# One layer of a streaming encoder on eight cores: the slabs of the attention's output projection cut another way, and the order of the stream written anew

## The chip, the cores and the metric

The kernel runs on the 8 NeuronCores of one Trainium2 chip, one program with different data on each. The metric is the device time of the slowest core, in microseconds. A core has TensorE (PE; PEld are its weight loads), VectorE (DVE), ScalarE (ACT), GpSimd (POOL) and SyncE (SP), which here issues nearly all transfers, and 16 DMA engines.

## The reference, cut to what matters

```python
h = rms_norm(x, attn_norm);  z = h @ w_in            # q_lat, kv_lat, k_rope, g_mla, u_lru, g_lru, m_mla, m_lru
y_mla = mla_branch(...)      # latent attention of 16 heads; ends with (o * silu(g_mla)) @ w_o_mla
y_lru = rglru_branch(...)    # convolution, gates, scan; ends with (h * silu(g_lru)) @ w_o_lru
merged = sigmoid(m_mla) * y_mla + sigmoid(m_lru) * y_lru
x = x + merged @ w_out
x = x + (p @ w_ple) * sigmoid(rms_norm(x, ple_norm) @ w_ple_gate)
return rms_norm(x, final_norm)
```

There are 512 tokens, a width of 2048, and one layer, all float32. Each core makes the output of 64 tokens of its own; for the recurrence and the keys it works through all tokens up to its own.

## The kernel before, in words

All weights are streamed through each core once, in 205 pieces called slabs. A slab is at most 128 partitions by 2048 float32 (1 MB); those named u are half as wide and those named gate an eighth. `ORDER` (L69) lists them by hand: `o_mla.3` is slab 3 of the attention's output projection, `u5.1` slab 1 of pair 5 of the recurrence. A slab's place in this list, from 0 to 204, is called its position here.

Each slab goes through the same four steps. SP issues its load into a place of a ring (L406 to L422). ScalarE copies it, rounded, as its high part (`split`, L442, instruction at L451). VectorE subtracts that from it for the low part (`low`, L748, instruction at L756). TensorE multiplies the high and the low part (all its products are at L1187, `mm`) and counts the slab as used. A slab of a projection with the core's own tokens (`project`, L1237) is 8 products of 512 columns. The slabs of wk and wv, which take the queries and the values into and out of the latent space, are 32 products of 128 columns each.

The raw slabs have a ring of 7 places, from position 159 on (`first_wide`, L212, set by the entry "sp wide") 13 places, as memory of the attention comes free. The low parts lie beside them. The high parts have a ring of 5 places (`HI_COLS`, L59): for wide slabs the high part of position s waits until TensorE has used position s - 5 (L446).

All other work is hung onto this stream. `PAIR_WORK` and `OTHER_WORK` (L97, L111) give each piece of each engine a slab and a distance: "dve gated 1": (("wv", 1, 0), 7) is done by VectorE after the low part of the slab seven positions behind wv1.0. ScalarE does its pieces after its high part, TensorE ahead of the slab. Each engine works in the order of these positions, so a piece that waits holds up all slabs behind it on its engine.

The end of the list runs so. The o_lru slabs (positions 133 to 152) are mixed with wk and wv of the two halves of the heads, 8 heads each. For each half: scores, softmax, "pe turn probs" (the probabilities are transposed), "pe latent" (probabilities times latents, accumulated over 11 us of products), "act latent" and "dve latent" (the result is split into a high and a low part, `ohl`, L927), the wv slabs, and "gated" (the values times their gate, split into `ostat`, L935 to L940). Then follow o_mla, ple, out and ple_gate.

The slabs of o_mla, out and ple_gate are `HALVED` (L357): slabs 0 to 7 hold two blocks of 128 rows and the first 1024 columns, 8 to 15 the other columns. TensorE so completes the first half of the columns at slab 7. These are folded and merged ("evacuate o_mla 0": L472 on ScalarE, L798, L1147, L1148 on VectorE), transposed ("pe turn o_mla 0") and split ("take o_mla 0", L1152), while the second half is streamed. The first half of the heads is enough for slabs 0 to 3; slab 4 needs the second half too (L1414). The slab ple.0 needs banks that VectorE frees after "gated 1" (`A_BEFORE`, L374), out.0 those that it frees after "evacuate ple", and out.0 needs the first "take o_mla".

The order, quoted where the attention ends:

```python
o_lru.11 o_lru.12 o_lru.13 o_lru.14 o_lru.15 wv1.0 o_mla.0 wv1.1 o_mla.1 o_mla.2 ple.0 o_mla.3 o_mla.4 o_mla.5 o_mla.6
o_mla.7 o_mla.8 o_mla.9 o_mla.10 o_mla.11 o_mla.12 ple.1 o_mla.13 o_mla.14 o_mla.15 out.0 out.1 out.2 out.3 out.4
```

Here wv1.0 is position 153, o_mla.0 154, wv1.1 155, o_mla.3 159 and o_mla.15 172.

Of the kernel before, what the change touches and what calls it, by code (L numbers as in the profile page):

```python
# [1525 lines left out]
```

## Time and profile before

| | us |
|---|---|
| median of 2 runs | 766.73 (764.95 to 768.51) |
| the profiled execution | 767.91 |
| its span on the slowest core, core 1 | 766.1 |
| spans of the other cores | 751.2 to 764.6 |
| core 1: TensorE busy | 680.1 (89%) |
| core 1: VectorE busy | 618.2 (81%) |
| core 1: ScalarE busy | 530.9 (69%) |

The span runs from the first to the last instruction of a core; the execution's own time is 1.8 us longer. Times in the rows are microseconds from the start of the span, mean durations nanoseconds. The granted clock (PEclk) is given as a share: 1.00 is TensorE's 2.4 GHz, 0.50 is 1.2 GHz. In brackets a timeline shows how long the engine had been idle before the row and what ended it.

### The profile page before, as it was taken

The page shows a single profiled execution, that of the slowest core. Times are in us where ns is not written, and L with a number is a line of the kernel's source. Part 1 is how long each engine was busy: PE and PEld are TensorE (multiplying, and loading weights), DVE is VectorE, ACT ScalarE, POOL GpSimd, SP SyncE. Part 2 cuts the span into 40 slices and gives each one's busy share as a digit, 9 for nine tenths or more (in the row PEclk, how much of TensorE's full clock was granted, in tenths as well). Part 3 has the DMA queues.
Part 4 walks back from the last instruction along what each step waited for, and adds up shares of the span by engine and source line. Part 5 has one row for each costly group of instructions (what it writes and reads, how often), then busy time and mean ns, then how long its engine had stood idle before and what let it go on. Part 6 is the DMA issues. An engine that isn't in the chain of part 4 may idle for free.

```text
span 766.1 us, 7689 instructions; the slowest of 8 cores (751.2 to 766.1 us)
## 1 busy us (share of the span) xinstructions
PE 680.1 (89%) x2956; PEld 543.3 (71%) x2956; DVE 618.2 (81%) x581; ACT 530.9 (69%) x481; POOL 1.4 (0%) x6
## 2 busy tenths in 40 slices
...
GB/s 260 339 116 239 157 258 236 307 190 274 154 245 252 243 258 118 280 201 226 338 192 231 276 227 323 59 110 220 217 348 202 298 305 314 347 344 349 329 293 27
DMA packets 32229, 185.88 MB, mean 243 GB/s; under 512 B 3840, under 2 KB 6272, under 8 KB 13248
## 3 DMA queue, kind: packets, MB, share of 16 engines
...
q8 instruction: 23, 0.38, 0.2%
...
q14 instruction: 14, 0.11, 0.1%
...
## 4 chain that ended last, share of the span: by engine, by line
PE 55%; DVE 31%; ACT 7%; DMA 4%; issue 2%; SPq 1%; DVEq 0%; ACTq 0%
PE ps L1187 54%; DVE wlo L756 14%; DVE more_lo L756 6%; DMA raw<-in_slab_u 3%; ACT whi L451 2%; DVE xraw L950 1%; DVE zt L798 1%; DVE h L947 1%; DMA raw<-in_slab_g_lru 1%; SPq L406 1%; DVE ptl L920 1%; DVE xc L813 1%; DVE prob L900 1%; ACT rr L518 0%; DVE kvraw L1094 0%
## 5 line engine op out<-in xcount | busy, mean ns | idle before, releaser
L756 DVE TENSOR_TENSOR wlo<-raw,whi 128x2048 fp32r<-128x2048 f32 (+2 forms) x182 | 335.8, 1889 | 35.5 <-ACT whi L451 29.3
L451 ACT ACTIVATE whi<-raw 128x2048 fp32r<-128x2048 f32 (+2 forms) x182 | 280.4, 1586 | 43.4 <-PE ps L1187 29.9
L1187 PE MATMUL ps<-h,whi 128*128 128x512 f32 x672 | 213.3, 403 | 3.2 <-DVE h L947 3.2
L1187 PEld LDWEIGHTS ps<-h,whi 128*128 128x128 f32 x672 | 128.0, 192 | 36.3 <-issue 5.8
L1187 PE MATMUL ps<-h,wlo 128*128 128x512 f32 x320 | 127.9, 400 | 0.0
L1187 PE MATMUL ps<-whi,h 128*128 128x512 f32 x272 | 78.3, 402 | 7.5 <-DVE wlo L756 7.2
L1187 PE MATMUL ps<-wlo,h 128*128 128x512 f32 x272 | 77.2, 398 | 0.0
L1187 PEld LDWEIGHTS ps<-h,wlo 128*128 128x128 f32 x320 | 61.1, 191 | 15.1
L1187 PEld LDWEIGHTS ps<-whi,h 128*128 128x128 f32 x272 | 50.1, 188 | 24.1 <-DVE wlo L756 12.6
L1187 PEld LDWEIGHTS ps<-wlo,h 128*128 128x128 f32 x272 | 51.5, 189 | 12.4
L756 DVE TENSOR_TENSOR more_lo<-more_raw,whi 128x2048 fp32r<-128x2048 f32 x22 | 49.0, 2285 | 0.4
L451 ACT ACTIVATE whi<-more_raw 128x2048 fp32r<-128x2048 f32 x22 | 41.1, 1906 | 2.7 <-PE ps L1187 1.4
L813 DVE SCALAR_TENSOR_TENSOR xc<-ps,vec,xc 128x511 f32<-128x511 f32 (+2 forms) x48 | 35.9, 748 | 2.7 <-ACT xc L491 1.0
L1187 PE MATMUL ps<-whi,x1stat 128*128 128x512 f32 x64 | 23.6, 454 | 7.1 <-DVE wlo L756 3.3
L1187 PE MATMUL ps<-whi,mstat 128*128 128x512 f32 x64 | 22.6, 436 | 6.7 <-DVEq L1154 4.0
L1187 PE MATMUL ps<-qn,whi 128*128 128x128 f32 x64 | 20.6, 347 | 5.0 <-issue 5.0
L1187 PE MATMUL ps<-whi,ostat 128*128 128x512 f32 x64 | 22.6, 437 | 0.5 <-DVE wlo L756 0.3
L1187 PE MATMUL ps<-ones,fold 128*128 128x1 f32 x32 | 7.4, 354 | 17.3 <-DVE fold L983 17.3
L503 ACT ACTIVATE rr<-ps,vec 128x512 f32<-128x512 f32 x16 | 10.9, 684 | 16.8 <-PE ps L1187 16.8
L1187 PEld LDWEIGHTS ps<-whi,x1stat 128*128 128x128 f32 x64 | 12.6, 210 | 13.6 <-DVE wlo L756 6.4
L1187 PEld LDWEIGHTS ps<-qn,whi 128*128 128x128 f32 x64 | 16.7, 262 | 6.2 <-issue 6.2
L1187 PEld LDWEIGHTS ps<-whi,mstat 128*128 128x128 f32 x64 | 12.0, 202 | 12.3 <-issue 4.4
...
## 6 DMA issues: line engine op xcount, KB each, us to landing
...
```

The source lines that it names most:

```text
L406: sp.dma_start(xraw[:, 2 * n:2 * n + 2], xt[:, 2 * n:2 * n + 2]).then_inc(x_landed[n], 16)
L451: act.activation(high_of(s, 0, widths[s]), loaded(s, 0, widths[s]), ACT.Copy).then_inc(hi_ready, 1)
L503: act.activation(rr[:, t], ps[:, bank], ACT.Sigmoid, bias=vec[:, V_BRG + c:V_BRG + c + 1]).then_inc(ri_ready, 1)
L756: dve.tensor_tensor(low_of(s, 0, widths[s]), loaded(s, 0, widths[s]), high_of(s, 0, widths[s]).bitcast(F32), ALU.subtract).then_inc(lo_rea ...
L798: step(dve.tensor_tensor(here, banks_of(name, e, e, g0, g1), here, ALU.add))
L813: step(dve.scalar_tensor_tensor(xc[:, t, late:], u[:, 0:S - late], vec[:, col:col + 1], xc[:, t, late:], ALU.mult, ALU.add))
L900: dve.tensor_scalar(prob[:, n], prob[:, n], smx[:, 2, n:n + 1], None, ALU.mult).then_inc(p_ready, 1)
L920: step(dve.tensor_tensor(ptl[:], ps[:, 0:4], pth[:].bitcast(F32), ALU.subtract))
L947: dve.tensor_tensor(h2[:, :, k, 1], by_tile(xraw[:, k]), h2[:, :, k, 0].bitcast(F32), ALU.subtract).then_inc(h_lo, 1)
L950: dve.scalar_tensor_tensor(xraw[:, k], xraw[:, k], vec[:, V_ATTN + k:V_ATTN + k + 1], ps[:, 6], ALU.mult, ALU.mult).then_inc(h_ready, 1)
L1187: return pe.matmul(o, l, r, start=start, stop=stop, skip_group_check=True)
```

## The change

The slabs of o_mla hold one block of 128 rows and all 2048 columns, as those of o_lru do. TensorE runs over them block by block, so that all columns are complete at o_mla.15 only, and the second half of the heads is needed at o_mla.8 (`KD // 2` in place of `KD // 4`). The folds are still done in two pieces (`IN_PIECES`), now both behind o_mla.15. The host lays the weights out to match. The order of the stream and nearly all distances are written anew. Now o_mla.0 is position 153, wv1.0 154, wv1.1 155, o_mla.4 159, o_mla.8 163, o_mla.15 170, ple.0 171, ple.1 172 and out.0 173. The gated values of the second half come at 163 on VectorE (160 before).

```diff
-u0.0 q.0 u0.1 u0.2 u0.3 q.1 q.2 q.3 u1.0 u1.1 u1.2 g_lru.0 gate0.0 g_lru.1 g_lru.2 gate0.1 g_lru.3 u1.3 g_lru.4 u2.0
-g_lru.5 g_lru.6 u2.1 g_lru.7 u2.2 g_lru.8 gate1.0 g_lru.9 gate1.1 g_lru.10 u2.3 g_lru.11 g_lru.12 g_lru.13 g_lru.14
-g_lru.15 u3.0 u3.1 gate2.0 u3.2 gate2.1 nope.0 nope.1 nope.2 nope.3 u3.3 u4.0 u4.1 gate3.0 rope.0 rope.1 u4.2 m_lru.0
-gate3.1 m_lru.1 m_lru.2 u4.3 u5.0 m_lru.3 m_lru.4 m_lru.5 m_lru.6 u5.1 m_lru.7 gate4.0 m_lru.8 m_lru.9 gate4.1
-m_lru.10 u5.2 m_lru.11 m_lru.12 u5.3 m_lru.13 m_lru.14 m_lru.15 u6.0 u6.1 u6.2 m_mla.0 m_mla.1 gate5.0 m_mla.2 m_mla.3
-gate5.1 u6.3 u7.0 m_mla.4 m_mla.5 m_mla.6 u7.1 u7.2 m_mla.7 gate6.0 gate6.1 m_mla.8 u7.3 m_mla.9 m_mla.10 m_mla.11
-m_mla.12 m_mla.13 m_mla.14 u8.0 m_mla.15 u8.1 u8.2 gate7.0 g_mla.0 gate7.1 g_mla.1 u8.3 g_mla.2 u9.0 u9.1 u9.2 g_mla.3
-g_mla.4 g_mla.5 g_mla.6 g_mla.7 kr.0 u9.3 g_mla.8 g_mla.9 g_mla.10 g_mla.11 g_mla.12 g_mla.13 g_mla.14 g_mla.15 wk0.0
-wk0.1 o_lru.0 o_lru.1 o_lru.2 o_lru.3 o_lru.4 o_lru.5 o_lru.6 wv0.0 wv0.1 o_lru.7 wk1.0 o_lru.8 o_lru.9 wk1.1 o_lru.10
-o_lru.11 o_lru.12 o_lru.13 o_lru.14 o_lru.15 wv1.0 o_mla.0 wv1.1 o_mla.1 o_mla.2 ple.0 o_mla.3 o_mla.4 o_mla.5 o_mla.6
-o_mla.7 o_mla.8 o_mla.9 o_mla.10 o_mla.11 o_mla.12 ple.1 o_mla.13 o_mla.14 o_mla.15 out.0 out.1 out.2 out.3 out.4
...
+u0.0 q.0 u0.1 u0.2 u0.3 q.1 q.2 q.3 u1.0 u1.1 gate0.0 u1.2 g_lru.0 g_lru.1 g_lru.2 gate0.1 g_lru.3 g_lru.4 u1.3
+g_lru.5 g_lru.6 u2.0 u2.1 u2.2 gate1.0 g_lru.7 gate1.1 g_lru.8 g_lru.9 u2.3 g_lru.10 g_lru.11 g_lru.12 g_lru.13 u3.0
+g_lru.14 g_lru.15 u3.1 gate2.0 u3.2 gate2.1 nope.0 nope.1 nope.2 nope.3 u3.3 u4.0 u4.1 rope.0 rope.1 u4.2 gate3.0
+m_lru.0 gate3.1 m_lru.1 u4.3 m_lru.2 m_lru.3 m_lru.4 u5.0 m_lru.5 m_lru.6 u5.1 m_lru.7 gate4.0 m_lru.8 m_lru.9 gate4.1
+m_lru.10 m_lru.11 u5.2 m_lru.12 u5.3 m_lru.13 m_lru.14 u6.0 m_lru.15 u6.1 u6.2 m_mla.0 m_mla.1 m_mla.2 gate5.0 m_mla.3
+gate5.1 m_mla.4 m_mla.5 u6.3 u7.0 m_mla.6 u7.1 u7.2 m_mla.7 gate6.0 m_mla.8 m_mla.9 gate6.1 u7.3 m_mla.10 m_mla.11
+m_mla.12 u8.0 m_mla.13 m_mla.14 m_mla.15 u8.1 u8.2 gate7.0 g_mla.0 gate7.1 g_mla.1 u8.3 g_mla.2 u9.0 g_mla.3 u9.1
+g_mla.4 g_mla.5 g_mla.6 u9.2 kr.0 g_mla.7 u9.3 g_mla.8 g_mla.9 g_mla.10 g_mla.11 g_mla.12 g_mla.13 g_mla.14 g_mla.15
+wk0.0 wk0.1 o_lru.0 o_lru.1 o_lru.2 o_lru.3 o_lru.4 o_lru.5 o_lru.6 wv0.0 wv0.1 o_lru.7 wk1.0 o_lru.8 o_lru.9 wk1.1
+o_lru.10 o_lru.11 o_lru.12 o_lru.13 o_lru.14 o_lru.15 o_mla.0 wv1.0 wv1.1 o_mla.1 o_mla.2 o_mla.3 o_mla.4 o_mla.5
+o_mla.6 o_mla.7 o_mla.8 o_mla.9 o_mla.10 o_mla.11 o_mla.12 o_mla.13 o_mla.14 o_mla.15 ple.0 ple.1 out.0 out.1 out.2
...
-    "pe latent 1": (("wv", 1, 0), -1), "act latent 1": (("wv", 1, 0), 0), "dve latent 1": (("wv", 1, 0), 0),
-    "act gated 1": (("wv", 1, 0), 7), "dve gated 1": (("wv", 1, 0), 7), "act evacuate o_lru": (("o_lru", 0, 15), 1),
+    "pe latent 1": (("wv", 1, 0), -1), "act latent 1": (("wv", 1, 0), -1), "dve latent 1": (("wv", 1, 0), -1),
+    "act gated 1": (("wv", 1, 0), 10), "dve gated 1": (("wv", 1, 0), 9), "act evacuate o_lru": (("o_lru", 0, 15), 1),
...
-    "act evacuate o_mla 0": (("o_mla", 0, 7), 4), "act evacuate o_mla 1": (("o_mla", 0, 15), 3),
-    "dve evacuate o_mla 0": (("o_mla", 0, 7), 9), "dve evacuate o_mla 1": (("o_mla", 0, 15), 3),
-    "pe turn o_mla 0": (("o_mla", 0, 7), 8), "pe turn o_mla 1": (("o_mla", 0, 15), 2),
+    "act evacuate o_mla 0": (("o_mla", 0, 15), 2), "act evacuate o_mla 1": (("o_mla", 0, 15), 2),
+    "dve evacuate o_mla 0": (("o_mla", 0, 15), 2), "dve evacuate o_mla 1": (("o_mla", 0, 15), 2),
+    "pe turn o_mla 0": (("o_mla", 0, 15), 3), "pe turn o_mla 1": (("o_mla", 0, 15), 4),
...
-    "act evacuate ple": (("ple", 0, 1), 3), "dve evacuate ple": (("ple", 0, 1), 6),
+    "act evacuate ple": (("ple", 0, 1), 2), "dve evacuate ple": (("ple", 0, 1), 2),
...
-        HALVED = ("o_mla", "out", "ple_gate")
+        HALVED, IN_PIECES = ("out", "ple_gate"), ("o_mla", "out", "ple_gate")
...
-            first = BANK[name] + (2 * g0 + e if name in HALVED else 2 * e)
+            first = BANK[name] + (2 * g0 + e if name in HALVED else 2 * e + g0)
...
-                act.wait_ge(slab_used, at[FIRST_HALF[name] if g1 == 1 else LAST[name]] + 1)
+                act.wait_ge(slab_used, at[FIRST_HALF[name] if name in HALVED and g1 == 1 else LAST[name]] + 1)
...
-                    if name in HALF_READY and j == KD // 4:
+                    if name in HALF_READY and j == KD // (4 if name in HALVED else 2):
...
-    for name, of in (("o_lru", "w_o_lru"), ("ple", "w_ple")):
+    for name, of in (("o_lru", "w_o_lru"), ("o_mla", "w_o_mla"), ("ple", "w_ple")):
...
-    for name, of in (("o_mla", "w_o_mla"), ("out", "w_out"), ("ple_gate", "w_ple_gate")):
+    for name, of in (("out", "w_out"), ("ple_gate", "w_ple_gate")):
```

## Rows read from the trace of the kernel before

**Rows 1.** The cores: span and mean granted clock.
```profile
core 1: 766.1 us, clock 0.945
...
core 5: 751.2 us, clock 0.958
```
**Rows 2.** Core 1 by stages: stretch, length, engines' busy time, clock, DMA.
```profile
core 1: us, PE busy (x) PEld busy (x) DVE busy (x) ACT busy (x) POOL busy (x), PEclk, DMA share, GB/s
...
60.00:290.00 230.00, 221.66 (x976) 177.49 (x974) 196.57 (x200) 182.26 (x175) 0.00 (x0) 0.99 0.74 238
290.00:300.00 10.00, 10.00 (x41) 9.15 (x41) 6.14 (x5) 3.77 (x3) 0.00 (x0) 0.54 0.38 143
300.00:460.00 160.00, 156.38 (x677) 123.82 (x676) 130.24 (x119) 117.26 (x112) 0.96 (x1) 1.00 0.66 237
...
604.00:751.00 147.00, 121.41 (x479) 91.29 (x478) 140.03 (x95) 113.92 (x83) 0.00 (x0) 0.89 0.92 315
```
**Rows 3.** VectorE's longest wait from 604 to 751: total, times, longest.
```profile
DVE ohl L927 <- ACT ohl L690: 9.5, 1, 9.5
```
**Rows 4.** VectorE's costliest groups from 604 to 751: busy us, mean ns, idle before.
```profile
L756 DVE TENSOR_TENSOR wlo<-raw,whi 128x2048 fp32r<-128x2048 f32 x29 | 64.6, 2285 | 0.8 <-DVE mstat L1152 0.2 <-DVE zt L798 0.2
L756 DVE TENSOR_TENSOR more_lo<-more_raw,whi 128x2048 fp32r<-128x2048 f32 x22 | 49.0, 2285 | 0.4
```
**Rows 5.** Timeline of VectorE on core 1, from the latents on.
```profile
604.17 2.87 DVE L927 TENSOR_TENSOR ohl<-ps,ohl 128x512 fp32r<-128x512 f32 x4 [9.50 <-ACT ohl L690]
607.28 2.59 DVE L798 TENSOR_TENSOR zt<-ps,zt 64x1024 f32<-64x1024 f32 x2 [0.24 <-DVE ohl L927]
610.11 11.10 DVE L756 TENSOR_TENSOR wlo<-raw,whi 128x2048 fp32r<-128x2048 f32 x5 [0.24 <-DVE zt L798]
```
**Rows 6.** Timeline of VectorE on core 5, the latents of the second half.
```profile
590.50 2.87 DVE L927 TENSOR_TENSOR ohl<-ps,ohl 128x512 fp32r<-128x512 f32 x4 [9.53 <-ACT ohl L690]
```
**Rows 7.** Timeline of TensorE on core 1: wv1.0, o_mla.0, o_mla.1, ple.0 begin.
```profile
607.29 0.30 PE L1187 MATMUL ps<-ohl,whi 128*128 128x128 f32 x1 [1.91 <-DVEq L929]
...
612.46 1.22 PE L1187 MATMUL ps<-whi,ostat 128*128 128x512 f32 x2 [0.34 <-DVE wlo L756]
...
619.82 0.68 PE L1187 MATMUL ps<-whi,ostat 128*128 128x512 f32 x2
...
627.36 2.04 PE L1187 MATMUL ps<-whi,pstat 128*128 128x512 f32 x4 [3.60 <-DVEq L938]
```
**Rows 8.** TensorE on core 1: first products of wk0.0 and wk1.1, and of what follows each.
```profile
477.46 0.45 PE L1187 MATMUL ps<-qn,whi 128*128 128x128 f32 x1 [3.43 <-issue]
...
484.31 7.03 PE L1187 MATMUL ps<-con,z 128*128 128x64 f32 x32
...
561.10 0.30 PE L1187 MATMUL ps<-qn,whi 128*128 128x128 f32 x1 [1.12 <-issue]
...
564.70 1.14 PE L1187 MATMUL ps<-whi,hls 128*128 128x512 f32 x4
```
**Rows 9.** The stretch of wk0 by stages: core 1, then core 5.
```profile
477.40:498.30 20.90, 20.84 (x97) 20.87 (x98) 9.40 (x6) 7.19 (x7) 0.00 (x0) 0.50 0.21 80
...
477.40:498.30 20.90, 18.52 (x82) 15.75 (x83) 12.38 (x9) 14.71 (x14) 0.00 (x0) 0.84 0.35 120
```
**Rows 10.** Timeline of ScalarE on core 1: the high part of position 160.
```profile
620.08 1.92 ACT L451 ACTIVATE whi<-more_raw 128x2048 fp32r<-128x2048 f32 x1 [1.45 <-PE ps L1187]
```
**Rows 11.** Timeline of TensorE on core 1: the turn of the second half's probabilities.
```profile
585.92 1.97 PE L1272 MATMUL ps<-con,prob 128*128 128x128 f32 x16 [1.33 <-DVEq L902]
```
**Rows 12.** Core 1 by stretches of 10 us, where TensorE idles before 460.
```profile
140.00:150.00 10.00, 8.44 (x36) 6.50 (x35) 5.53 (x4) 8.34 (x9) 0.00 (x0) 1.00 0.96 320
230.00:240.00 10.00, 6.95 (x30) 5.26 (x28) 9.68 (x10) 9.12 (x9) 0.00 (x0) 1.00 0.66 219
240.00:250.00 10.00, 9.97 (x36) 7.95 (x37) 9.79 (x9) 3.97 (x4) 0.00 (x0) 0.83 0.88 268
350.00:360.00 10.00, 8.55 (x37) 6.62 (x36) 6.63 (x5) 7.42 (x8) 0.00 (x0) 1.00 0.90 334
360.00:370.00 10.00, 8.66 (x37) 6.50 (x35) 8.00 (x7) 9.94 (x9) 0.00 (x0) 1.00 0.77 239
```

More of the change, by code:

```diff
@@ L84 @@
+ple_gate.3 ple_gate.4 ple_gate.5 ple_gate.6 ple_gate.7 ple_gate.8 ple_gate.9 ple_gate.10 ple_gate.11 ple_gate.12
+ple_gate.13 ple_gate.14 ple_gate.15
 """
@@ L110 @@
+    "act split {p}": ("gate", 0, (0, 5, 5, 2, 1, 1, 2, 2)),
+    "dve conv {p}": ("u", 3, (4, 5, 8, 6, 5, 8, 3, 10)),
+    "dve gated {p} 0": ("gate", 0, (4, 5, 3, 3, 9, 4, 5, 5)),
+    "dve gated {p} 1": ("gate", 1, (2, 7, 5, 6, 6, 2, 2, 6)),
+    "dve scan {p}": ("gate", 1, (11, 12, 6, 9, 9, 7, 10, 7)),
+    "dve split {p}": ("gate", 0, (0, 2, 0, 2, -1, -1, 0, 1)),
+    "dve spread {p}": ("gate", 1, (5, 8, 6, 6, 7, 6, 5, 7)),
 }
 OTHER_WORK = {
-    "act evacuate q": (("q", 0, 3), 1), "dve evacuate q": (("q", 0, 3), 2), "pe turn q": (("q", 0, 3), 2),
@@ L124 @@
-    "dve hls": (("kr", 0, 0), 4), "act keys": (("kr", 0, 0), -3), "dve key angles": (("kr", 0, 0), -4),
-    "act key sines": (("kr", 0, 0), 0), "dve key tables": (("kr", 0, 0), 1), "act kv first": (("kr", 0, 0), 0),
[2 rows of a table removed]
+    "act evacuate q": (("q", 0, 3), 2), "dve evacuate q": (("q", 0, 3), 2), "pe turn q": (("q", 0, 3), 2),
+    "act take q": (("q", 0, 3), 6), "pe sums q": (("q", 0, 3), 3), "act norm q": (("q", 0, 3), 7),
+    "dve norm q": (("q", 0, 3), 5), "act sines": (("q", 0, 3), 2), "dve p low": (("q", 0, 3), 26),
@@ new lines @@
+    "pe turn rope": (("m_lru", 0, 15), 2), "act take m_lru": (("m_lru", 0, 15), 4), "dve take rope": (("m_lru", 0, 15), 4),
+    "act evacuate m_mla": (("m_mla", 0, 15), 4), "dve evacuate m_mla": (("m_mla", 0, 15), 4),
+    "act take m_mla": (("m_mla", 0, 15), 11), "dve hlg": (("kr", 0, 0), -4), "act hls": (("kr", 0, 0), 1),
+    "dve hls": (("kr", 0, 0), 1), "act keys": (("kr", 0, 0), -1), "dve key angles": (("kr", 0, 0), -1),
+    "act key sines": (("kr", 0, 0), 1), "dve key tables": (("kr", 0, 0), 2), "act kv first": (("kr", 0, 0), -1),
[2 rows of a table added]
@@ new lines @@
+    "dve evacuate o_lru": (("o_lru", 0, 15), 1), "dve take o_lru": (("o_lru", 0, 15), 8), "sp wide": (("o_mla", 0, 0), 6),
+    "act evacuate o_mla 0": (("o_mla", 0, 15), 2), "act evacuate o_mla 1": (("o_mla", 0, 15), 2),
+    "dve evacuate o_mla 0": (("o_mla", 0, 15), 2), "dve evacuate o_mla 1": (("o_mla", 0, 15), 2),
+    "pe turn o_mla 0": (("o_mla", 0, 15), 3), "pe turn o_mla 1": (("o_mla", 0, 15), 4),
+    "act take o_mla 0": (("o_mla", 0, 15), 5), "dve take o_mla 0": (("o_mla", 0, 15), 4),
```

61 lines of the change are left out of this document (23 added, 38 removed), and 16 rows, old and new, of the table OTHER_WORK.

## The prediction, made before the result was known

> **What bounds the kernel now.** I read five views, in this order: the cores, the stages, VectorE's waits and groups in the last stage, its timeline there, and TensorE's timeline and clock around the attention.
>
> The cores first [rows 1]. The time is that of the slowest core, and here that is core 1 with 766.1 us against 751.2 on core 5, at granted clocks of 0.945 and 0.958. Then the stages of core 1 [rows 2]. From 60 to 460 us TensorE is all but full: it is busy 221.7 of 230, 10 of 10 and 156.4 of 160 us, which leaves it 12.0 us idle. From 604 to 751 us the picture turns round. TensorE is busy 121.4 of 147 us, 25.6 us idle, while VectorE is busy 140.0 of 147, and the DMA engines 0.92 of the stretch. VectorE's only long wait there is the 9.5 us just before 604.17, for the latents, behind TensorE and ScalarE [rows 3]. Nearly all its work is the low parts of the slabs: 29 + 22 instructions, 64.6 + 49.0 = 113.6 us, 2.29 us each [rows 4]; on the timeline five in a row take 11.10 us, so 2.22 us is the pace [rows 5].
>
> So up to 460 us TensorE sets the time, and from 604 us VectorE does, in a row almost without holes. The second point can be checked on another core. VectorE takes the latents at 604.17 on core 1 and at 590.50 on core 5 [rows 5, 6]; the ends follow 161.9 and 160.7 us later. What sets the cores apart happens before 604, where the clock differs: in one stretch of 20.9 us core 1 has a granted clock of 0.50 and core 5 0.84 [rows 9].
>
> **The change, part by part.** The profiled execution took 767.9 us (span 766.1 and 1.8 around it); the median of the runs shown is 766.7, 1.2 below. The sum is made against 767.9.
>
> *Nothing is added to any engine.* A slab of the attention's projection stays 8 products of 512 columns for TensorE, one high part for ScalarE, one low part for VectorE and 1 MB for the queue. Fold copies, adds, turns and takes keep their number and shapes; `banks_of` only names the same four banks in another order. All 205 slabs stay. What can change is waits.
>
> *The wait at ple.0 goes.* Before, ple.0 stands among the slabs of o_mla, and it needs the banks that VectorE frees after the gated values of the second half; TensorE waits 3.60 us for that [rows 7]. After, ple.0 and ple.1 come behind o_mla.15, and the second half of the heads is needed at o_mla.8 instead of o_mla.4. I cost the gain at nothing: TensorE has 25.6 us to spare in this stage and VectorE 7.0 [rows 2].
>
> *Both halves of o_mla are now folded behind o_mla.15.* Before, the first half was folded while the second was streamed. After, VectorE does 8 pieces for both halves behind the low part of ple.1, then the low parts of out.0 and out.1, the two adds of ple, and the take that out.0 waits for. With two such adds of full width 2.59 us [rows 5] and the half-width pieces at half of one of these, that is 8 x 0.65 + 4.44 + 2.59 + 0.65 = 12.9 us, and TensorE stands for some 11 us of it. This hides as long as VectorE still has low parts to make. There are five places for high parts, so the low part of out.5 needs out.0 done. VectorE comes to it 3 x 2.22 + 0.65 = 7.3 us after out.0 starts; out.0 takes some 1.9 us, 3.8 at half the clock, and its high part 1.92 more [rows 10]: 5.7 us at most. So the cost is nothing; with the cover gone it would be a few us.
>
> *One more slab ahead of the turn of the second half's probabilities* (o_lru.13, with o_mla.0 put ahead of wv1.0 in exchange). TensorE waits 1.33 us for the softmax at that turn [rows 11]; a slab there is 8 products of 8.44 / 36 = 0.234 us [rows 12], 1.9 us, so the turn comes 0.4 to 0.6 us late. I take +0.4.
>
> *wv1.0 comes one slab later, and this is a new wait.* After the latents the kernel before ran o_lru.15 first, then wv1.0, whose low part lay ready: it began at 607.29, wv1.1 ended at 619.82 [rows 7]. VectorE's program has the same order of positions in both: low part of position 153, latents, fold of o_lru, then the next low part. Position 153 was wv1.0 and becomes o_mla.0. So wv1.0 now waits for the first of the five low parts that start at 610.11 and cannot begin before 612.46, which is when position 154 began before [rows 5, 7]. Both wv slabs then run back to back: 32 products of 128x128 each, the shape of wk, for which the trace has 3.60 us at full clock (561.10 to 564.70) and 6.85 at half (477.46 to 484.31) [rows 8]. Behind them wait the five places: the high part of position 160 needs wv1.1 (155) done. At full clock wv1.1 ends at 619.7, the high part at 621.6, and VectorE, which is through with position 159 at 623.5, loses nothing. At half clock wv1.1 ends at 612.46 + 2 x 6.85 = 626.2, the high part at 628.1, and VectorE stands 4.6 us. (Before, ScalarE waited for this same slab until 620.08 [rows 10], without cost.) TensorE will have idled some 6.8 us ahead of wv1.0; the row nearest is wk on core 1, after a wait of 3.43 us: half clock, and it stayed so through 20.9 us of busy TensorE [rows 8, 9]. I take 4.6; the other end is 0.
>
> The Trainium skill, "TensorE: Matmul & The Clock Gate", Part 1, says that the throttled clock is the default state and that activity releases it. By that rule the first wv slab would release it and the stall would be nearer 0 than 4.6. The trace bears this out on core 5 only in part (0.84) and not on core 1 (0.50).
>
> *The places set anew before 460 us.* Here TensorE's idle time is the time. Three spots with long rows of wide slabs or close gates are opened up. gate6.1 no longer follows gate6.0 at once but has two slabs between: 1.4 of the 1.45 us idle of 350 to 360. m_mla.9 to 14 in a row get u8.0 among them: about 1.0 of 1.34. g_lru.11 to 15 get u3.0 among them: about 1.0 of 1.56. And u5.0 moves in among m_lru.2 to 6, next to the convolution of pair 4, where TensorE lost 3.05 us and then ran at a clock of 0.83 for 10 us (1.7 us more): I take half of both, 2.4 [rows 12]. That is -5.8. The bounds are wide: all idle time and clock loss of this stretch would be 12.0 + 1.7 + 4.6 (290 to 300 us at 0.54 [rows 2]) = -18.3; and new waits at spots that I can't see could cost as much as the known ones, +12.
>
> *The queue.* From position 162 on a slab is asked for 10 to 12 positions ahead, as before, so transfers shift by no more than TensorE does. Its two extra loads (x_own, gains) move up by one slab behind waits long past: nothing. Were VectorE faster, the DMA engines at 0.92 [rows 2] would be late next.
>
> Sum: 767.9 - 5.8 + 0.4 + 4.6 = 767.1, and 1.2 less on the median's footing: 766 us.
>
> **The rivals.**
>
> *A: the clock returns at wv.* For it: core 5's 0.84 [rows 9]. Against it: core 1, and it is the slowest core that counts. Without the 4.6: 761.
>
> *B: TensorE's stalls are the bound of the last stage.* For it: 25.6 us idle there, and waits like the 3.60 at ple.0. Against it: VectorE has only 7.0 us of holes to give back. 766 - 7 = 759 at best, with A 754.
>
> *C: the front gives back all.* -18.3 in place of -5.8 and no stall at wv: 767.9 - 18.3 + 0.4 - 1.2 = 749. For it: TensorE's idle time there is spread over few spots. Against it: its largest waits are for VectorE, which is as loaded as before.
>
> *D: slower, by the five places.* wv1.0 and wv1.1 at half clock hold up the high part of position 160, 4.6 + 0.4 us, and the front gives nothing, as each spot opened closes another row: 771.7. It decides at the start of wv1.1: is TensorE at 1.2 GHz there, the loss stands. For it: wv1.0 then starts after 6.8 us of idle time. Against it: four of the spots are visibly looser. With new waits in the front of the size of the old ones, +12, it is 784.
>
> *E: the change does nothing that can be seen.* The halves matter only to TensorE, and gains and losses elsewhere cancel within a microsecond: 766 too; it is counted with the forecast.
>
> **How the numbers follow.** The forecast with E 0.46 (its own range 763 to 769), A 0.17, B 0.08, C 0.10, D 0.19, of which 0.07 for the case with new waits. A measurement of this kernel tells about 2% from no change, 15.3 us: faster means under 751.4, slower over 782. Faster is C and a little of B: 0.11. Slower is the worse part of D: 0.07. The rest, 0.82, is within 2%. The range leaves out C's end and D's worse part: 752 to 777.
>
> **What would show it.** After: VectorE busy some 134 to 140 us of the 147 that follow its latents; no wait of TensorE at ple.0, but one of over 10 us at out.0; wv1.0 beginning just as a low part ends, some 8 us after the latents instead of 3; and, where the clock there is 0.50, ScalarE's high part of position 160 held up by TensorE and VectorE idle 4 to 5 us. From the latents to the end 162 us (clock back) to 167 us. Before 460 us TensorE idle 6 to 8 us instead of 12. The prediction is wrong if the stage after the latents is shorter than 160 us, if the wait at out.0 shows up as idle time of VectorE, or if the front moves by more than 10 us.

## The result, and the profile after

The changed kernel takes 762.6 us in the median (12 runs) beside 767.1 (11 runs) of the kernel before on the same chip. The ratio is 0.9925 [0.9901, 0.9949]: faster by 5.8 us [3.9, 7.6], well inside 2%. In some executions the cores of one die run at a lower clock than the others and take longer, whatever the kernel: ratios leave these executions out, medians count them, here and below.

The profiled execution took 763.8 us. The view of the cores [rows 1] now has core 2 as the slowest, 4.1 us below the slowest before at about the same granted clock, and core 3 as the fastest:

```profile
core 2: 762.0 us, clock 0.944
core 3: 746.0 us, clock 0.959
```

The stages of core 2, as in [rows 2]: stretch, length, PE, PEld, DVE, ACT and POOL busy with their instructions, granted clock, DMA share, GB/s. The last stage begins 10 us earlier, so its stretch is 594 to 741.

```profile
60.00:290.00 230.00, 223.45 (x983) 178.68 (x983) 196.22 (x200) 181.27 (x172) 0.00 (x0) 0.99 0.75 244
290.00:300.00 10.00, 10.00 (x61) 8.75 (x60) 9.16 (x10) 5.10 (x5) 0.00 (x0) 1.00 0.00 1
300.00:460.00 160.00, 155.06 (x670) 122.92 (x669) 135.26 (x126) 123.04 (x116) 0.95 (x1) 1.00 0.73 248
594.00:741.00 147.00, 117.49 (x459) 89.60 (x459) 134.50 (x91) 111.10 (x81) 0.00 (x0) 0.87 0.90 314
```

The reader is to see two things that pull in opposite directions. Between 290 and 300 us the clock is 1.00 where it was 0.54, and 61 products fit in where 41 did. (Two of the eight cores before had this fall. Core 2 now has a shorter one just ahead: 0.83 from 280 to 290.) In the last stage VectorE is busy 134.5 of 147 us instead of 140.0. The timeline of VectorE on core 2, from the latents on [rows 5], shows where the 5.5 us are:

```profile
594.06 2.87 DVE L927 TENSOR_TENSOR ohl<-ps,ohl 128x512 fp32r<-128x512 f32 x4 [9.53 <-ACT ohl L690]
597.17 2.59 DVE L798 TENSOR_TENSOR zt<-ps,zt 64x1024 f32<-64x1024 f32 x2 [0.24 <-DVE ohl L927]
600.00 11.10 DVE L756 TENSOR_TENSOR wlo<-raw,whi 128x2048 fp32r<-128x2048 f32 x5 [0.24 <-DVE zt L798]
612.52 2.29 DVE L756 TENSOR_TENSOR more_lo<-more_raw,whi 128x2048 fp32r<-128x2048 f32 x1 [1.42 <-ACT whi L451]
619.35 2.29 DVE L756 TENSOR_TENSOR more_lo<-more_raw,whi 128x2048 fp32r<-128x2048 f32 x1 [4.54 <-ACT whi L451]
```

The latents come at 594.06 instead of 604.17, 10.1 us earlier. Behind the five low parts, positions 154 to 158, VectorE waits 1.42 us for the high part of position 159 and 4.54 for that of position 160: 6.0 us. The accounts close: 10.1 less and 6.0 more make 4.1.

The timeline of TensorE on core 2 over the same time, the first two products of wv1.0 and what follows the last of wv1.1 [rows 7]:

```profile
600.01 2.04 PE L1187 MATMUL ps<-whi,ostat 128*128 128x512 f32 x4 [6.62 <-issue]
601.85 1.91 PE L1187 MATMUL ps<-wlo,ostat 128*128 128x512 f32 x4
603.56 0.31 PE L1187 MATMUL ps<-ohl,whi 128*128 128x128 f32 x1
603.67 0.41 PE L1187 MATMUL ps<-ohl,wlo 128*128 128x128 f32 x1
...
617.11 2.01 PE L1187 MATMUL ps<-whi,ostat 128*128 128x512 f32 x4
```

TensorE stands 6.62 us, then runs o_mla.0, and wv1.0 starts at 603.56. The idle time is marked "issue", but its end fits VectorE: the fold of o_lru, which frees the four banks that o_mla.0 writes, ends at 597.17 + 2.59 = 599.76, and the program has TensorE wait for these banks there (`b_free`). On all 24 cores traced with this last stage, o_mla.0 starts 0.25 us behind that fold. The 64 products of both wv slabs last until 617.11, 13.55 us or 0.21 us each; the high part of position 160 can only come then.

On core 3 of the same execution VectorE loses nothing there. Its timeline behind the five low parts, then TensorE's:

```profile
602.04 4.72 DVE L756 TENSOR_TENSOR more_lo<-more_raw,whi 128x2048 fp32r<-128x2048 f32 x2
```
```profile
591.03 2.05 PE L1187 MATMUL ps<-whi,ostat 128*128 128x512 f32 x4 [6.62 <-issue]
592.88 1.91 PE L1187 MATMUL ps<-wlo,ostat 128*128 128x512 f32 x4
594.59 0.31 PE L1187 MATMUL ps<-ohl,whi 128*128 128x128 f32 x1
...
595.89 0.27 PE L1187 MATMUL ps<-ohl,wlo 128*128 128x128 f32 x1
596.00 0.28 PE L1187 MATMUL ps<-ohl,whi 128*128 128x128 f32 x1
```

The same idle 6.62 us, the same o_mla.0 at the half clock, wv1.0 the same 9.5 us behind the latents. But 1.3 us into wv1.0 the products step by 0.11 us: the clock is back at 2.4 GHz, and wv1.1 is done in time. So it was on six of the eight cores (on 1 and 7 the clock was back by the last product of o_mla.0). By core, from the same two timelines ("half" counts the products of both wv slabs that step by about 0.21 us):

| core | latents at | to the end | half, of 64 | VectorE's stall |
|---|---|---|---|---|
| 0 | 594.10 | 161.0 | 6 | 0.2 |
| 1 | 585.59 | 161.8 | 0 | 0 |
| 2 | 594.06 | 167.9 | 62 | 6.0 |
| 3 | 585.08 | 160.9 | 5 | 0 |
| 4 | 592.90 | 161.1 | 5 | 0 |
| 5 | 586.27 | 167.7 | 62 | 6.0 |
| 6 | 593.73 | 161.5 | 8 | 0.4 |
| 7 | 585.41 | 160.6 | 0 | 0 |

The waits of TensorE on core 2 behind the latents, longest first, have the one that was forecast at out.0, and none at ple.0:

```profile
PE ps L1187 <- DVEq L1154: 10.9, 1, 10.9
PE ps L1187 <- issue: 6.6, 1, 6.6
```

VectorE works through that wait (9.05 and 9.44 of the 10 us in 650 to 660 and 660 to 670), so it costs nothing.

### The profile page after: what moved, and what is told of

Read it like the earlier page. It is cut to its first block, busy times and chain, and to the rows that moved or that the text cites. A ratio compares the mean times of both kernels' runs of the same rounds, so it can differ in the third digit from the quotient of the medians.

```text
span 762.0 us, 7689 instructions; the slowest of 8 cores (746.0 to 762.0 us)
## 1 busy us (share of the span) xinstructions
PE 677.0 (89%) x2956; PEld 542.2 (71%) x2956; DVE 618.4 (81%) x581; ACT 530.8 (70%) x481; POOL 1.4 (0%) x6
## 4 chain that ended last, share of the span: by engine, by line
PE 49%; DVE 32%; ACT 8%; DMA 6%; issue 3%; SPq 1%; DVEq 0%; ACTq 0%
PE ps L1187 48%; DVE wlo L756 13%; DVE more_lo L756 6%; ACT whi L451 3%; DVE xc L813 2%; DMA raw<-in_slab_m_mla 2%; DMA xraw<-in_xt 2%; DMA raw<-in_slab_m_lru 2%; DVE xraw L950 1%; DMA raw<-in_slab_u 1%; DVE ii L838 1%; DVE zt L798 1%; DVE h L947 1%; SPq L406 1%; DVE ii L836 1%
## 5 line engine op out<-in xcount | busy, mean ns | idle before, releaser
L756 DVE TENSOR_TENSOR wlo<-raw,whi 128x2048 fp32r<-128x2048 f32 (+2 forms) x182 | 335.9, 1889 | 32.8 <-ACT whi L451 26.1
L451 ACT ACTIVATE whi<-raw 128x2048 fp32r<-128x2048 f32 (+2 forms) x182 | 280.8, 1587 | 43.0 <-PE ps L1187 18.6
L1187 PE MATMUL ps<-h,whi 128*128 128x512 f32 x672 | 212.8, 402 | 8.2 <-DVE wlo L756 5.0
L1187 PEld LDWEIGHTS ps<-h,whi 128*128 128x128 f32 x672 | 127.2, 191 | 43.0 <-DVE wlo L756 7.1
L1187 PE MATMUL ps<-h,wlo 128*128 128x512 f32 x320 | 127.7, 399 | 0.0
L1187 PE MATMUL ps<-whi,h 128*128 128x512 f32 x272 | 77.5, 399 | 2.5 <-DVE wlo L756 1.2
L1187 PE MATMUL ps<-wlo,h 128*128 128x512 f32 x272 | 76.4, 395 | 0.0
L1187 PEld LDWEIGHTS ps<-h,wlo 128*128 128x128 f32 x320 | 60.8, 190 | 14.9
L1187 PEld LDWEIGHTS ps<-whi,h 128*128 128x128 f32 x272 | 50.5, 188 | 17.2 <-DVE wlo L756 4.3
L1187 PEld LDWEIGHTS ps<-wlo,h 128*128 128x128 f32 x272 | 51.1, 188 | 12.4
L756 DVE TENSOR_TENSOR more_lo<-more_raw,whi 128x2048 fp32r<-128x2048 f32 x22 | 49.4, 2286 | 6.5 <-ACT whi L451 6.0
L451 ACT ACTIVATE whi<-more_raw 128x2048 fp32r<-128x2048 f32 x22 | 41.2, 1907 | 10.8 <-PE ps L1187 10.5
L1187 PE MATMUL ps<-whi,mstat 128*128 128x512 f32 x64 | 21.8, 423 | 15.0 <-DVEq L1154 10.9
L1187 PE MATMUL ps<-whi,x1stat 128*128 128x512 f32 x64 | 23.8, 456 | 4.7 <-DVE x1stat L1168 2.5
L1187 PE MATMUL ps<-whi,ostat 128*128 128x512 f32 x64 | 20.2, 441 | 8.6 <-issue 6.6
L1187 PEld LDWEIGHTS ps<-whi,mstat 128*128 128x128 f32 x64 | 11.8, 196 | 19.9 <-issue 11.1
L1187 PE MATMUL ps<-ones,fold 128*128 128x1 f32 x32 | 7.4, 354 | 17.6 <-DVE fold L983 17.6
L1187 PE MATMUL ps<-qn,whi 128*128 128x128 f32 x64 | 19.8, 337 | 3.4 <-issue 3.4
L1187 PEld LDWEIGHTS ps<-whi,ostat 128*128 128x128 f32 x64 | 12.3, 205 | 14.6 <-issue 8.8
L498 ACT ACTIVATE xchi<-xc 128x1024 fp32r<-128x1024 f32 x8 | 8.5, 1058 | 19.9 <-DVEq L840 10.7
L1187 PEld LDWEIGHTS ps<-whi,x1stat 128*128 128x128 f32 x64 | 12.8, 215 | 10.8 <-DVE wlo L756 3.7
```

What stands on the lines that cost most here:

```text
L451: act.activation(high_of(s, 0, widths[s]), loaded(s, 0, widths[s]), ACT.Copy).then_inc(hi_ready, 1)
L498: act.activation(xchi[:], xc[:], ACT.Copy).then_inc(xc_hi, 1)
L756: dve.tensor_tensor(low_of(s, 0, widths[s]), loaded(s, 0, widths[s]), high_of(s, 0, widths[s]).bitcast(F32), ALU.subtract).then_inc(lo_rea ...
L1187: return pe.matmul(o, l, r, start=start, stop=stop, skip_group_check=True)
```

## The experiments

Every ratio is to the kernel before on the same chip (767 to 768 us). In kernels whose tables are written one entry to a line, line numbers are 76 higher: L832 is L756, L1263 is L1187, L527 is L451.

### The last stage

**One value slab ahead again.** The changed kernel with wv1.0 back ahead of o_mla.0. All pieces hung on wv1.0 get a distance larger by one, so that they keep their positions. One piece moves: "sp wide", which opens six more raw places, hangs on o_mla.0 and comes at position 160 instead of 159.

```diff
-... o_lru.15 o_mla.0 wv1.0 wv1.1 o_mla.1 ...
+... o_lru.15 wv1.0 o_mla.0 wv1.1 o_mla.1 ...
-    "pe latent 1": (("wv", 1, 0), -1),
+    "pe latent 1": (("wv", 1, 0), 0),
...
```

> The changed kernel with wv1.0 and o_mla.0 swapped back (wv1.0 at position 153, o_mla.0 at 154), every piece of work left at its position. Theory (the loss of the last stage is wv1.0 starting behind the fold of o_lru, at half clock, and holding up the five places for high parts): VectorE no longer stands at position 160 on any core, latents to end 161 to 162 us on the slowest core instead of 167.9, time 757 to 758 us. Rival (the loss comes from folding both halves of o_mla behind o_mla.15): the stage stays at 166 to 168 us on the slowest core and the time at 762 to 763 us.

Measured: 758.5 us, 0.9864 [0.9819, 0.9908]. The stall of 6 us is gone on every core, and the stage lasts 160.5 to 162.9 us. Two timelines of its slowest core, VectorE behind the fold and TensorE at wv1.0 and behind wv1.1:

```profile
601.43 13.30 DVE L832 TENSOR_TENSOR wlo<-raw,whi 128x2048 fp32r<-128x2048 f32 x6 [0.24 <-DVE zt L874]
614.66 2.29 DVE L832 TENSOR_TENSOR more_lo<-more_raw,whi 128x2048 fp32r<-128x2048 f32 x1
```
```profile
598.61 0.30 PE L1263 MATMUL ps<-ohl,whi 128*128 128x128 f32 x1 [3.79 <-DVEq L1005]
...
612.45 1.15 PE L1263 MATMUL ps<-whi,ostat 128*128 128x512 f32 x4
```

Here too wv1.0 runs at 0.21 us a product for nearly all of its 32. But it starts 3.1 us behind the latents and not 9.5, since the fold isn't in its way. Behind o_mla.0 the clock is back, all but one product of wv1.1 step by 0.11 us, and it ends at 612.45: one high part of 1.9 us later VectorE arrives at position 160. So one value slab at the half clock, started early, costs nothing. This run alone can't tell the late start from the slow clock, as it is spared both; but the six cores of the changed kernel that started late, with the clock back, lost next to nothing either. At 9.5 us behind the latents it takes the slow clock too to lose the 6 us. The rival is out: both halves are still folded behind o_mla.15 here. The cover is thin, though: core 6 lost 0.7 us.

**Products to keep the clock.** The changed kernel with 20 products of 512 columns ahead of wv1.0, whose results nobody reads.

```diff
+                if key == ("wv", 1, 0):
+                    pe.wait_ge(a_free, A_BEFORE["wv1"])
+                    pe.wait_ge(o_lo, 2)
+                    for n in range(20):
+                        mm(ps[:, 3], ostat[:, 0], ostat[:, 0:4].rearrange("q h n -> q (h n)"), True, True)
                 pe.wait_ge(lo_ready, s + 1)
```

> The changed kernel with 20 extra products of 512 columns on TensorE between the latents and wv1.0, into a bank nobody reads (20 x 0.23 = 4.7 us, while wv1.0's low part is not ready anyway). Theory (the stall is the clock): both wv slabs run at full clock on all cores, no stall at position 160, latents to end 161 to 162 us everywhere, time 757 to 758 us. Rival (the stall is the late start of wv1.0, whatever the clock, or the extra products delay it): VectorE still stands at position 160 on the slowest core, time 762 us or more.

Measured: 763.9 us, 0.9959 [0.9933, 0.9986]: a miss of 6 us. The timelines of TensorE, then VectorE, on its slowest core say why:

```profile
599.52 2.04 PE L1187 MATMUL ps<-whi,ostat 128*128 128x512 f32 x4 [6.62 <-issue]
601.36 1.91 PE L1187 MATMUL ps<-wlo,ostat 128*128 128x512 f32 x4
603.07 5.98 PE L1187 MATMUL ps<-ostat 128*128 128x512 f32 x20
608.89 0.22 PE L1187 MATMUL ps<-ohl,whi 128*128 128x128 f32 x1
...
615.98 1.16 PE L1187 MATMUL ps<-whi,ostat 128*128 128x512 f32 x4
```
```profile
614.61 2.29 DVE L756 TENSOR_TENSOR more_lo<-more_raw,whi 128x2048 fp32r<-128x2048 f32 x1 [4.00 <-ACT whi L451]
618.19 2.29 DVE L756 TENSOR_TENSOR more_lo<-more_raw,whi 128x2048 fp32r<-128x2048 f32 x1 [1.28 <-ACT whi L451]
```

I had put the products behind TensorE's idle time instead of into it. They run from 603.07 to 608.89, when wv1.0 would already have been under way. They did what they were for: on all eight cores no product of wv steps at the half pace, and both slabs take 7.1 us. But they end at 615.98, 22.4 us behind this core's latents (593.57), hardly sooner than the 23.05 us at the half clock on core 2 of the changed kernel, and VectorE stands 3.8 to 5.3 us on every core. So the miss speaks for the places, as the rival had it: what counts is when TensorE is through with wv1.0 and wv1.1, by whatever cause. In the first 3.5 us of the idle time the products would have nowhere to go, as all eight banks hold latents or o_lru. Behind that VectorE has taken the latents (at 594.06 + 2.87 = 596.93 on core 2 of the changed kernel), four banks are free, and 3.1 us of idle time are left; to put them there wasn't tried.

**Both value slabs ahead.**

```diff
-... o_lru.15 o_mla.0 wv1.0 wv1.1 o_mla.1 ...
+... o_lru.15 wv1.0 wv1.1 o_mla.0 o_mla.1 ...
```

> The changed kernel with both value slabs of the second half ahead of the first slab of the attention's projection, so that neither waits for the fold of the recurrence's projection. Theory that the stall at position 160 is all that the new last stage costs: none on any core, whatever the clock, 757 to 759 us, ratio 0.987 to 0.989, like the kernel with one of them ahead. Rival, that the first projection slab, which now comes later, holds up its own place: VectorE stalls one place later, 762.

Measured: 767.9 us, 0.9999 [0.9978, 1.0019]. The theory missed by 10 us. The stall behind the five low parts was 1.5 to 3.2 us, but the stage lasted 165.8 to 172.2 us. The entry "sp wide" hangs on o_mla.0, and I had moved it along with the slab, to position 161. In the next run it is at 160, as in the run with one value slab ahead (the text below says 159, which is where the changed kernel has it):

```diff
-    "sp wide": (("o_mla", 0, 0), 6),
+    "sp wide": (("o_mla", 0, 0), 5),
```

> Both value slabs ahead of the first slab of the attention's projection as in the run before, but the extra raw places open at position 159 again (distance 5 behind o_mla.0 instead of 6). Theory that the loss of that run came from the queue alone, which had 0.44 of the DMA engines busy from 597 to 620 us there against 0.70 in the kernel with one value slab ahead: 757 to 760 us, ratio 0.988, 161 to 162 us from the latents to the end on every core. Rival, that two value slabs ahead of the projection cost time by themselves: 765 or more.

Measured: 762.2 us, 0.9921 [0.9899, 0.9943]; the stage lasts 162.3 to 164.8 us. Three windows of the same stretch, 597 to 620, on the slowest core of each: with one slab ahead, with both and the late queue, with both and the queue kept. The last but one column is the share of the DMA engines.

```profile
597.00:620.00 23.00, 21.39 (x105) 19.19 (x106) 22.19 (x13) 20.31 (x12) 0.00 (x0) 0.78 0.70 243
```
```profile
597.00:620.00 23.00, 19.33 (x83) 18.22 (x84) 18.86 (x13) 17.27 (x14) 0.00 (x0) 0.63 0.44 142
```
```profile
597.00:620.00 23.00, 20.14 (x88) 18.92 (x89) 19.69 (x13) 17.53 (x13) 0.00 (x0) 0.63 0.59 197
```

So both answers had a part. The queue made up 5.7 us of the 9.4 between these orders: at 161 in place of 160, with nothing else changed, SP stands up to 22.4 us there in one wait for TensorE (10.1 at 160), 142 GB/s flow where 197 do, and the stage, which has the DMA engines at 0.99 from 620 to 700, never makes it up. Part of the rest is the place again. Both slabs run at the half clock (49 to 63 of 64 products on every core), and on the slowest core wv1.1 ends some 17 us behind the latents, as with one slab ahead. But it is position 154 now: the high part that needs its place is that of 159, one low part earlier, and VectorE waits 2.6 of the 3.7 us that remain:

```profile
615.78 2.29 DVE L832 TENSOR_TENSOR wlo<-raw,whi 128x2048 fp32r<-128x2048 f32 x1 [2.01 <-ACT whi L527]
618.65 2.29 DVE L832 TENSOR_TENSOR more_lo<-more_raw,whi 128x2048 fp32r<-128x2048 f32 x1 [0.57 <-ACT whi L527]
```

**The new last stage alone.** The changed kernel with positions 0 to 130, and what hangs on them, as before.

```diff
-u0.0 q.0 ... u1.1 gate0.0 u1.2 g_lru.0 ... g_mla.15
+u0.0 q.0 ... u1.1 u1.2 g_lru.0 gate0.0 ... g_mla.15
 wk0.0 wk0.1 ... o_lru.15 o_mla.0 wv1.0 wv1.1 ...
```

> The changed kernel with the order and distances of positions 0 to 130 taken from before: the new cut of o_mla and the new places from 131 on alone. Theory: slower than before by the stall at position 160 on the slowest core, 771 to 773 us, latents to end 167 to 168 us on the cores where the wv slabs run at half clock and 161 to 162 on the others. Rival (the new last stage is neutral or a gain, and the stall belongs to the new front): 765 to 767 us.

Measured: 771.3 us, 1.0052 [1.0019, 1.0086]: 4.0 us slower. Four of eight cores stall, for 6.0 us each. The slowest core of that execution isn't one of them: it had its latents only at 606.16.

**The changed kernel again,** nothing edited.

> The changed kernel once more, unchanged, on the same chip as the others. 762.6 us, ratio 0.9925. By theory some cores, not always the same, run both value slabs at the half clock and lose 6 us at position 160; the others lose nothing there and need 161 to 162 us from the latents to the end, the stalled ones 167 to 168. By the rival that something fixed on cores 2 and 5 causes it, those two and no others stall again.

Measured: 762.4 us, 0.9912 [0.9878, 0.9946]. This time cores 0, 2, 4, 5 and 7 stall, so nothing fixed on cores 2 and 5 causes it. VectorE on core 5:

```profile
613.96 2.29 DVE L756 TENSOR_TENSOR more_lo<-more_raw,whi 128x2048 fp32r<-128x2048 f32 x1 [1.43 <-ACT whi L451]
620.78 2.29 DVE L756 TENSOR_TENSOR more_lo<-more_raw,whi 128x2048 fp32r<-128x2048 f32 x1 [4.54 <-ACT whi L451]
```

Over the three executions with this last stage 11 of 24 cores have 62 products of 64 at the half pace, a stall of 6.0 us and 166.7 to 168.4 us from the latents to the end. The other 13 have 0 to 8, at most 0.4 us and 160.6 to 162.6. Nothing lies between.

### The stages ahead

**The new front alone.** The kernel before, o_mla in halves and all, with the new order and distances for positions 0 to 130.

```diff
-u0.0 q.0 ... u1.1 u1.2 g_lru.0 gate0.0 ... g_mla.15
+u0.0 q.0 ... u1.1 gate0.0 u1.2 g_lru.0 ... g_mla.15
 wk0.0 wk0.1 ... o_lru.15 wv1.0 o_mla.0 wv1.1 ...
```

> The kernel before with only the order and distances of the slabs up to g_mla.15 (positions 0 to 130) taken from the changed kernel; cut of o_mla and everything from position 131 on as before. Theory (all of the gain was made ahead of position 131, 9 us on each core, and has nothing to do with the cut of o_mla): 758 us, latents to end 161 to 162 us. Rival (part of the gain needs the new last stage, or the gain is only the clock on some cores): 761 to 765 us.

Measured: 757.9 us, 0.9859 [0.9812, 0.9907]: 10.8 us [7.1, 14.4] for the front alone. With the new cut and one value slab ahead it was 758.5. So the rest of the new last stage, with the cut of o_mla, gives or takes nothing that shows.

**The front in three parts.** At positions 63 and 93 both orders have used up the same slabs, so each part can be set by itself. The part in the middle, 63 to 92, and its complement:

```diff
-m_lru.10 u5.2 m_lru.11 m_lru.12 u5.3 m_lru.13 m_lru.14 m_lru.15 u6.0 u6.1 u6.2 m_mla.0 m_mla.1 gate5.0 m_mla.2 m_mla.3
-gate5.1 u6.3 u7.0 m_mla.4 m_mla.5 m_mla.6 u7.1 ...
+m_lru.10 m_lru.11 u5.2 m_lru.12 u5.3 m_lru.13 m_lru.14 u6.0 m_lru.15 u6.1 u6.2 m_mla.0 m_mla.1 m_mla.2 gate5.0 m_mla.3
+gate5.1 m_mla.4 m_mla.5 u6.3 u7.0 m_mla.6 u7.1 ...
```

> The kernel before, whole last stage included, with only positions 63 to 92 in the new order (the convolution of pair 4 and what follows it up to the first gate of pair 6). Theory that the gain is spread over the whole front: from the position marks of the two traces this part is worth 101.0 us on core 1 before against 97.2 on core 2 after, so 3 to 4 us: 763.5, ratio 0.995. Rival, that only the convolution's term was too small and everything that the forecast missed lies here: 2.4 becomes 6 to 7 us, 761, ratio 0.992. Rival, that the order of this part does nothing by itself: 767.4, ratio 1.000.

Measured: 765.9 us, 0.9978 [0.9960, 0.9996]: between the spread gain and none.

> The complement: positions 0 to 62 and 93 to 130 in the new order, 63 to 92 and the last stage as before. Spread theory: 2.7 us up to position 63 and 4.1 behind position 93 by the marks, 6.5 us: 761, ratio 0.991. Rival, the forecast's own terms for these two parts (1.0 for u3.0, 1.4 for gate6.1, 1.0 for u8.0) are right and the middle holds the rest: 764, ratio 0.9955.

Measured: 759.8 us, 0.9895 [0.9870, 0.9920]: the spread theory's gain or a little more. These two texts put the convolution of pair 4 into the middle part. That was wrong: u5.0 stands ahead of position 63, and the spot of 230 to 250 us [rows 12] with it. By parts the forecast's terms are 1.0 + 2.4 = 3.4 us for positions 0 to 62, nothing for 63 to 92, and 1.4 + 1.0 = 2.4 for 93 to 130. The next run has the first part alone, the one after it the last, then the last two together:

```diff
-... g_lru.11 g_lru.12 g_lru.13 g_lru.14 g_lru.15 u3.0 ... m_lru.2 u4.3 u5.0 m_lru.3 m_lru.4 m_lru.5 ...
+... g_lru.11 g_lru.12 g_lru.13 u3.0 g_lru.14 g_lru.15 ... u4.3 m_lru.2 m_lru.3 m_lru.4 u5.0 m_lru.5 ...
```

> The kernel before with only positions 0 to 62 in the new order (the recurrence's gates among u2 to u5). By the position marks of the traces this part is worth 1.1 to 1.8 us on the slower cores, so 766 us, ratio 0.998, and positions 93 to 130 then hold some 6 us of the 8.1 that both ends gave. Rival, the forecast's split: 1.0 here. Rival, that a better served VectorE here also loosens what follows: 762 or less, ratio 0.993.

Measured: 769.6 us, 1.0006 [0.9978, 1.0035]: nothing that shows.

```diff
-gate6.0 gate6.1 m_mla.8 u7.3 m_mla.9 m_mla.10 m_mla.11 m_mla.12 m_mla.13 m_mla.14 u8.0 m_mla.15 ...
+gate6.0 m_mla.8 m_mla.9 gate6.1 u7.3 m_mla.10 m_mla.11 m_mla.12 u8.0 m_mla.13 m_mla.14 m_mla.15 ...
```

> The kernel before with only positions 93 to 130 in the new order (gate6.1 apart from gate6.0, u8.0 among the slabs of m_mla, and the rest up to the keys). Additive theory: both ends gave 8.1 us and the first alone nothing, so all 8 lie here: 760, ratio 0.990. Rival, the forecast's terms (1.4 for gate6.1 and 1.0 for u8.0): 765.5, ratio 0.997. Rival, that the parts need one another, by the position marks 3 to 4 us here: 764, ratio 0.995.

Measured: 762.2 us, 0.9916 [0.9887, 0.9945]: most of the gain, far more than the forecast's 2.4 us. For the two together, whose edit is this diff and that of the middle:

> Positions 63 to 130 in the new order, 0 to 62 and the last stage as before. Additive theory: everything the new front gives, 758 to 759 us, ratio 0.987 to 0.988, since the first part alone gave nothing. Rival, that the first part matters only once the spots behind it are open: 760 to 762, ratio 0.990 to 0.992.

Measured: 762.7 us, 0.9932 [0.9894, 0.9969]: nearer to the rival; the additive theory's 0.987 to 0.988 lies outside the interval.

Three numbers of each profile tell the parts apart: TensorE's idle time from 60 to 450 and the time at which the first product of wk0 starts, both as the mean of all eight cores, and the clock of 290 to 300.

| new positions | gain, us | idle time, mean | wk0 starts, mean | cores under 0.9 at 290 to 300 |
|---|---|---|---|---|
| none | 0 | 11.5 | 473.5 | 2 of 8 |
| 0 to 62 | -0.5 [-2.7, 1.7] | 11.0 | 473.6 | 5 of 8 |
| 63 to 92 | 1.7 [0.3, 3.1] | 12.2 | 473.5 | 0 of 8 |
| 93 to 130 | 6.5 [4.2, 8.7] | 7.9 | 467.6 | 1 of 8 |
| 0 to 62, 93 to 130 | 8.1 [6.1, 10.0] | 6.4 | 467.0 | 3 of 8 |
| 63 to 130 | 5.2 [2.4, 8.1] | 7.9 | 467.4 | 0 of 8 |
| all | 10.8 [7.1, 14.4] | 7.0 | 464.4 | 0 of 8 |

The last part takes idle time away, the middle one keeps the clock, the first does nothing by itself. It isn't worthless, though: with the middle and the last new, it brings wk0 3.0 us forward (467.4 to 464.4; 463.9 to 464.9 in all seven profiles with the whole front new), and so the rival of the last text, that it matters only once the spots behind it are open, has the traces for it. The gains in the second column are too rough to show that, as the intervals of 5.2 and 10.8 overlap. Windows of 350 to 370 us show the last part at work: core 3 with that part alone, its slowest core, and the changed kernel's core 2 (in [rows 12] TensorE has 8.55 and 8.66 there):

```profile
350.00:360.00 10.00, 10.00 (x44) 7.77 (x42) 5.44 (x5) 7.32 (x8) 0.00 (x0) 1.00 1.01 308
360.00:370.00 10.00, 9.26 (x39) 7.13 (x39) 9.85 (x8) 9.96 (x9) 0.00 (x0) 1.00 0.99 312
```
```profile
350.00:360.00 10.00, 10.00 (x44) 8.04 (x44) 8.39 (x9) 9.77 (x12) 0.00 (x0) 1.00 0.55 197
360.00:370.00 10.00, 10.00 (x45) 8.05 (x44) 7.91 (x5) 8.46 (x8) 0.00 (x0) 1.00 0.97 312
```

The stretch of 280 to 300 with only the first part new (core 2), and with only the middle new (core 7), each on one of its two slowest cores:

```profile
280.00:290.00 10.00, 7.96 (x38) 7.00 (x36) 9.44 (x8) 7.68 (x7) 0.00 (x0) 0.79 0.84 282
290.00:300.00 10.00, 10.00 (x37) 8.38 (x37) 6.23 (x7) 3.03 (x3) 0.00 (x0) 0.70 0.00 0
```
```profile
280.00:290.00 10.00, 9.25 (x41) 7.12 (x40) 8.32 (x8) 6.81 (x6) 0.00 (x0) 1.00 0.93 288
290.00:300.00 10.00, 9.89 (x60) 8.39 (x59) 9.47 (x9) 5.89 (x6) 0.00 (x0) 1.00 0.44 160
```

What the first part wins at 230 to 240 (8.77 busy on all eight cores; 6.95 in [rows 12]) it loses at 90 to 100 (7.38 to 8.80; before, 9.35 or 9.36 on every core) and at 280 to 290 (6.03 to 8.62 on all eight; before, three cores were under 9). There the rows above have TensorE idle 2.04 us and the clock falling. The middle's order takes most of that fall away. Over all profiles the clock of 290 to 300 is under 0.9 on 13 of 40 cores with the middle as before, and on none of 72 with it new; that of 280 to 290 on 12 of 40 and 4 of 72. As an estimate from the clocks of 270 to 310, the fall costs a core 1.7 us on average with the middle as before and 0.1 with it new.

## Why the prediction was right, and where not

The forecast was 766 us, "same", and 752 to 777; it came out at 762.6, 5.8 us faster by the ratio. That the sum came so near is partly luck: the front gave some 5 us more than its term, and the stall took 1.4 us more, the other way. The picture behind it, TensorE up to 460 and VectorE from the latents on, stood: where nothing stalls, the last stage takes 160.5 to 163.5 us from the latents, whatever was changed ahead of them. Its terms did less well.

*The front, -5.8: too small.* New front alone: 10.8 us [7.1, 14.4]; in the profile the latents come 10.1 us earlier, just above the 10 that the forecast itself had named as its limit. The single terms missed more than the sum. The first part had 3.4 us in the forecast and gave none by itself. The last had 2.4 and gave 6.5 [4.2, 8.7]. The middle had nothing and keeps a clock loss away that stood in [rows 2], 4.6 us on core 1, and only in the forecast's bound. What failed is the rule "a spot that opens is worth about its idle time": the spots of 140 and 230 to 250 did open, but TensorE was then idle at 90 to 100 (7.61 busy on core 2). From 60 to 460 core 2 is idle 11.5 us, not the 6 to 8 that I gave. But 2.8 of these are a wait for kvraw at 458.88, which on core 1 was 3.1 us and came at 468.31, behind the stretch; without it 8.7 stand against 12.0. Of the 5.9 us by which the last part brings wk0 forward, 3.7 are idle time from 60 us to wk0 and, as an estimate, 1.1 the clock; the rest is not settled.

*The stall at position 160, +4.6: the right place, 6.0 us, and not on every core.* The bank was missed. I had wv1.0 wait for its own low part and start 8.3 us behind the latents. But o_mla.0 stands ahead of it, and needs the banks of o_lru, which VectorE frees with the fold behind the latents; it ran at the half clock, and wv1.0 started at 9.5. Those 1.2 us are most of the 1.4 by which the stall is larger. The +0.4 for the turn of the probabilities doesn't show: TensorE no longer waits there, and 18.2 us lie between the turn and VectorE's taking of the latents as before.

*Rival A, the clock returns at wv: true on 13 of 24 cores.* I had set it against the forecast as an either-or for the kernel, and it is one for each core and execution. My row for it was misread. Core 5's 0.84 [rows 9] is no return: its wk0 starts at 469.62, 7.8 us before core 1's, and so the row compares two pieces of work. That wk0 ran at the full clock from its start, with 0.69 us of idle time before it, and the clock fell within wk0.1 (core 5):

```profile
469.50:473.20 3.70, 3.58 (x32) 3.62 (x33) 3.42 (x2) 0.48 (x1) 0.00 (x0) 1.00 1.01 399
480.00:485.40 5.40, 5.40 (x23) 5.02 (x22) 2.63 (x3) 2.85 (x3) 0.00 (x0) 0.50 0.11 12
```

So 7.8 of the 13.7 us between these cores' latents were there before wk0, not in the stretch that I named. A nearer row was wv itself: on all eight cores of the kernel before, the products of wv1.0 slowed to 0.21 us, and from the fifth step of wv1.1 on at the latest they were at 0.11.

In the profiled execution the slowest core was one of the stalled ones; without the stall it would have ended at 756, beside 755.2 on the next, and the execution at 757.8 with the 1.8 us around the span. With one value slab ahead that is what came: 758.5. The Trainium skill, "TensorE: Matmul & The Clock Gate", Part 1, says that the throttled clock is the default and that activity releases it. The traces agree on those 13 cores, and under 20 products of 512 columns on all eight; on 11 cores the clock stayed at 1.2 GHz through the products of both wv slabs, back to back over 13.5 us.

*Costed at nothing, and so it was.* The wait at ple.0 is gone without a gain, and the fold of both halves behind o_mla.15 holds TensorE for 10.9 us (forecast: some 11) behind VectorE's work. The new cut is worth 758.5 against 757.9, nothing that shows. The queue too moved with no loss: the extra places open at 159 as before, and with one value slab ahead at 160, also without loss. At 161 the run with both ahead lost 5.7 us.

*Rival B* is refuted, as no stage without a stall was shorter than 160.5 us. *C* came nearer than its 0.10: the front gave back 10 of its 18, and the stall stayed. *D's* mechanism is real: where the front stays old the kernel is 4.0 us [1.5, 6.6] slower (D had 5.0), but the new front more than pays for it.
